# Layer 1 modulation row moved from the front stage into the projection, and attention values projected first

## The diff under test

`front` stops after layer 0's twelve blocks; its 16 spectrum units keep their turns. In `project`, GpSimd loads layer 1's twelve blocks into two buffers. VectorE sums each block over its eight parts in one of two totals, TensorE sums a total over the partitions with a vector of ones, and VectorE adds the bias; GpSimd stores the row. The values (v) are projected first, each tile's product behind that tile's transposes, and the row products stand behind products 7 to 18. The diff, cut:

```diff
+PROJECT_ORDER = (2, 0, 1, 3, 4)
-ALL_MOD_BLOCKS = 2 * MOD_BLOCKS
+LAST_TURN = 24
...
-            for b in range(4, ALL_MOD_BLOCKS + 2):
+            for b in range(4, MOD_BLOCKS + 2):
...
-            if b < ALL_MOD_BLOCKS:
+            if b < MOD_BLOCKS:
                 pe.wait_ge(m.front_landed[b % FRONT_RING], 16 * (b // FRONT_RING + 1))
...
+    first_row_after = 7
-    products = [(0, "q", f) for f in range(4)] + [(1, part, f) for f in range(4) for part in ("k", "kc")]
-    products += [(2, "v", t) for t in range(TT + CT)] + [(3, "u", t) for t in range(TT)] + [(4, "g", t) for t in range(TT)]
+    products = [(0, "v", t) for t in range(TT + CT)]
+    products += [(1, "q", f) for f in range(4)] + [(2, part, f) for f in range(4) for part in ("k", "kc")]
+    products += [(3, "u", t) for t in range(TT)] + [(4, "g", t) for t in range(TT)]
...
+        def _(pool):
+            for b in range(MOD_BLOCKS + 1):
+                if b < MOD_BLOCKS:
+                    if b >= 2:
+                        pool.wait_ge(m.mod_total_ready, b - 1)
+                    pool.dma_start(mod_ring[:, b % 2], modulation_block(a, 1, b)).then_inc(m.mod_block_landed[b % 2], 16)
+                if b >= 1:
+                    if b == 1:
+                        pool.dma_start(bias[:], a["mod_b"][1:2, 0:HALF]).then_inc(m.mod_bias1_landed, 16)
+                    pool.wait_ge(m.mod_row1_ready, b)
+                    pool.dma_start(m.mod_saved[:, (b - 1) * HALF:b * HALF], row[:]).then_inc(m.mod_row1_stored, 16)
+                    if b < MOD_BLOCKS:
+                        pool.dma_start(bias[:], a["mod_b"][1:2, b * HALF:(b + 1) * HALF]).then_inc(m.mod_bias1_landed, 16)
...
+            def add_block(b):
+                dve.wait_ge(m.mod_block_landed[b % 2], 16 * (b // 2 + 1))
+                if b >= 2:
+                    dve.wait_ge(m.mod_total_summed, b - 1)
+                out = total[:, b % 2, :]
+                for k in range(KT):
+                    w = mod_ring[:, b % 2, k, :]
+                    if k == 0:
+                        last = dve.tensor_scalar(out, w, m.cond_own[:, 0:1], None, ALU.mult)
+                    else:
+                        last = dve.scalar_tensor_tensor(out, w, m.cond_own[:, k:k + 1], out, ALU.mult, ALU.add)
+                    if k < KT - 1:
+                        m.vector.link(dve, last)
+                last.then_inc(m.mod_total_ready, 1)
+            def finish_row(b):
+                dve.wait_ge(m.mod_bias1_landed, 16 * (b + 1))
+                dve.wait_ge(m.mod_total_summed, b + 1)
+                if b >= 1:
+                    dve.wait_ge(m.mod_row1_stored, 16 * b)
+                is_scale = b * HALF // D in (1, 4)
+                dve.scalar_tensor_tensor(row[:], m.psum[0:1, row_bank, :], 1.0 if is_scale else 0.0, bias[:], ALU.add, ALU.add).then_inc(m.mod_row1_ready, 1)
+            dve.wait_ge(m.rows_transposed, m.turned_before + 2 * (TT + 1))
+            for b in range(MOD_BLOCKS + 1):
+                if b < MOD_BLOCKS:
+                    add_block(b)
+                if b >= 1:
+                    finish_row(b - 1)
...
-            pe.wait_ge(m.columns_ready, m.turned_before + 2 * (TT + CT))
+            turn(0)
             for i, (n, what, j) in enumerate(products):
+                if what == "v":
+                    if j + 1 < TT + CT:
+                        turn(j + 1)
+                    pe.wait_ge(m.columns_ready, m.turned_before + 2 * (j + 1))
...
+                b = i - first_row_after
+                if 0 <= b < MOD_BLOCKS:
+                    pe.wait_ge(m.mod_total_ready, b + 1)
+                    if b >= 1:
+                        pe.wait_ge(m.mod_row1_ready, b)
+                    pe.matmul(m.psum[0:1, row_bank, :], m.ones[:, 0:1], total[:, b % 2, :], start=True, stop=True).then_inc(m.mod_total_summed, 1)
```

More of the change, by code:

```diff
@@ L166, with modulation_block @@
 SPECTRUM_UNITS = 16
-def modulation_block(a, b):
-    return a["mod_w"][b // MOD_BLOCKS, b % MOD_BLOCKS]
+def modulation_block(a, layer, b):
+    return a["mod_w"][layer, b]
 def modulation_rows(b):
-    if b < MOD_BLOCKS:
-        return [(b + min(b, MOD_CTX_BLOCKS) + who, who) for who in range(2 if b < MOD_CTX_BLOCKS else 1)]
-    return [(b + MOD_CTX_BLOCKS, 0)]
+    return [(b + min(b, MOD_CTX_BLOCKS) + who, who) for who in range(2 if b < MOD_CTX_BLOCKS else 1)]
 def front(nc, m, a):
-    turns = range(ALL_MOD_BLOCKS + 1)
+    turns = range(LAST_TURN + 1)
     with ExitStack() as scope:
@@ L204, in front @@
         inv_l1 = m.xm[:, 0, :]
-        mod_row = m.xm[0:1, 1, :].rearrange("p (s n) -> p s n", s=2)
         highest = m.x[0:1, 0, :].rearrange("p (s n) -> p s n", s=2)
@@ L209, in load_weights @@
         def load_weights(sp, b):
-            sp.dma_start(ring[b % FRONT_RING], modulation_block(a, b)).then_inc(m.front_landed[b % FRONT_RING], 16)
+            sp.dma_start(ring[b % FRONT_RING], modulation_block(a, 0, b)).then_inc(m.front_landed[b % FRONT_RING], 16)
         def load_bias(sp, b):
[L213 to L218, removed]
+            source = a["mod_b"][0:1, b * HALF:(b + 1) * HALF]
+            sp.dma_start(bias[:, b % 2, :], source.to_broadcast([P, HALF])).then_inc(m.mod_bias_landed[b % 2], 16)
         @block.sync
@@ L237, in _ @@
                 sp.dma_start(decay[:, t, :], a["decay"][t * P:(t + 1) * P, :]).then_inc(m.decay_landed[t], 16)
-            for b in range(4, ALL_MOD_BLOCKS + 2):
+            for b in range(4, MOD_BLOCKS + 2):
                 for group_ready in m.mod_group_ready:
                     sp.wait_ge(group_ready, b - FRONT_RING + 1)
-                if b < ALL_MOD_BLOCKS:
+                if b < MOD_BLOCKS:
                     load_weights(sp, b)
                 else:
[L245 to L249, removed]
+                    n = b - MOD_BLOCKS
+                    load_block(m, sp, PROJECT_FIRST + n, a["ab_w_in"][PROJECT_ORDER[n]])
+                sp.wait_ge(m.mod_row_taken, modulation_rows(b - 4)[-1][0] + 1)
+                load_bias(sp, b - 2)
                 if b == 4:
@@ L257, in _ @@
                     sp.dma_start(decay[:, t % 2, :], a["decay"][t * P:(t + 1) * P, :]).then_inc(m.decay_landed[t % 2], 16)
[L258 to L268, removed]
+            sp.dma_start(m.ident[:], a["ident"]).then_inc(m.setup_landed, 16)
+            sp.dma_start(m.ranks[:], a["ranks"]).then_inc(m.setup_landed, 16)
+            sp.wait_ge(m.filter_ready, 4 * TT)
+            for t in range(1, TT):
+                sp.dma_start(m.x[:, t, :], a["x"][0, t * P:(t + 1) * P, :]).then_inc(m.setup_landed, 16)
+            sp.wait_ge(m.highest_stored, 32)
+            sp.dma_start(m.x[:, 0, :], a["x"][0, 0:P, :]).then_inc(m.setup_landed, 16)
         def modulation_tensor(pe, b):
-            if b < ALL_MOD_BLOCKS:
+            if b < MOD_BLOCKS:
                 pe.wait_ge(m.front_landed[b % FRONT_RING], 16 * (b // FRONT_RING + 1))
@@ L284, in modulation_broadcast @@
         def modulation_broadcast(pe, b):
-            if b >= 1:
+            if 1 <= b <= MOD_BLOCKS:
                 pe.wait_ge(m.mod_parts_taken, b)
@@ L291, in modulation_broadcast @@
                         pe.wait_ge(m.mod_row_taken, i - 1)
[L292 to L297, removed]
+                    pe.matmul(m.psum[:, 2 + i % 2, :], m.picks[:, who, :], parts[:, (b - 1) % 2, :], start=True, stop=True).then_inc(m.mod_row_ready, 1)
         def filter_tensor(pe, n):
@@ L360, in modulation_vector @@
         def modulation_vector(dve, n):
-            if n < ALL_MOD_BLOCKS:
+            if n < MOD_BLOCKS:
                 for group_ready in m.mod_group_ready:
@@ L366, in modulation_row_vector @@
         def modulation_row_vector(dve, n):
-            if n >= 1:
+            if 1 <= n <= MOD_BLOCKS:
                 b = n - 1
-                is_scale = (b % MOD_BLOCKS) * HALF // D in (1, 4)
-                cols = slice(b % MOD_BLOCKS * HALF, (b % MOD_BLOCKS + 1) * HALF)
+                is_scale = b * HALF // D in (1, 4)
+                cols = slice(b * HALF, (b + 1) * HALF)
                 dve.wait_ge(m.mod_bias_landed[b % 2], 16 * (b // 2 + 1))
@@ L373, in modulation_row_vector @@
                     dve.wait_ge(m.mod_row_ready, i + 1)
[L374 to L382, removed]
+                    out = m.mod[:, cols] if who == 0 else m.xm[:, 2:4, :].rearrange("p t d -> p (t d)")[:, cols]
+                    dve.scalar_tensor_tensor(out, m.psum[:, 2 + i % 2, :], 1.0 if is_scale else 0.0, bias[:, b % 2, :],
+                                             ALU.add, ALU.add).then_inc(m.mod_row_taken, 1)
         def filter_vector(dve, n):
@@ L443, in _ @@
                 modulation_row_vector(dve, n)
[L445 to L448, removed]
         def store_spectrum(act, i):
@@ L469, in _ @@
             act.activation(m.cond_silu[:, :, 0:2].rearrange("p k c -> p c k"), cond[:], ACT.Silu).then_inc(m.silu_done, 1)
+            act.activation(m.cond_own[:], cond[:, 0, :], ACT.Silu).then_inc(m.silu_own_done, 1)
```

(55 more changed lines are left out.)

## What the kernel has to compute

```python
for i in range(DEPTH):                                   # DEPTH = 2, D = 1024
    mod = (jax.nn.silu(c) @ mod_w[i] + mod_b[i])[:, None, :]   # mod_w[i] is 1024 x 6144
    sh1, sc1, g1, sh2, sc2, g2 = jnp.split(mod, 6, axis=-1)
    h = modulate(x, sh1, sc1)                            # x * (1 + scale) + shift, 512 rows
    if i % 2 == 0:
        h_ctx = modulate(ctx, csh1, csc1)                # 256 rows, from c_ctx
        y, _ = mixer_ab(h, h_ctx, ab_w_in[j], ...)       # p = h @ w_in: q, k, v, u, gv
    else:
        y = hyena(h, ...)                                # long convolution by a filter made from weights
    x = layer_norm(DN_ALPHA * x + g1 * y, ...)
    x = layer_norm(DN_ALPHA * x + g2 * peer(modulate(x, sh2, sc2), ...), ...)
```

## The kernel as it stood

| what | value |
|---|---|
| time, median of 3 runs | 3585.91 us (3581.87 to 3593.31) |
| time of the profiled execution | 3582.96 us |
| its span in the profile | 3580.9 us |
| mean granted TensorE clock | 0.969 |
| TensorE busy in the span | 3014.5 us (84%) |
| VectorE busy in the span | 2233.9 us (62%) |
| GpSimd busy in the span | 1313.4 us (37%) |
| first projection product starts | 215.66 us |
| last projection products end | 383.27 us (364.65 + 18.62) |

### Profiler output for the unedited kernel

How to read it: one execution, slowest core, us unless ns; L and a number is a source line. 1 busy time by engine, 2 the same in 40 slices (tenths; PEclk the granted TensorE clock), 3 DMA queues, 4 the chain that set the end, 5 groups by cost and what they waited for, 6 DMA issues and landing times. The chain is left out here.

```text
span 3580.9 us, 30190 instructions
## 1 busy us (share of the span) xinstructions
PE 3014.5 (84%) x7748; PEld 1312.2 (37%) x7748; DVE 2233.9 (62%) x5028; ACT 1038.2 (29%) x3111; POOL 1313.4 (37%) x1112
## 2 busy tenths in 40 slices
PE   7999899899997777777778989889998787778776
PEld 2344454344442232232223444334443232223222
DVE  4320568666666777676664366766666676667667
ACT  1011442233333333333331000333333333333332
POOL 0000323444444445544540000444444444554553
PEclk9999999999999999999999999899999999999999
DMA  8921217999999999999994112999999999999997
GB/s 341 381 87 51 88 71 296 421 421 421 418 421 420 416 393 422 422 410 422 422 422 172 71 59 94 388 421 421 422 416 421 416 399 422 422 422 412 422 422 329
DMA packets 173014, 1227.96 MB, mean 343 GB/s; under 512 B 20082, under 2 KB 22131, under 8 KB 32174
## 3 DMA queue, kind: packets, MB, share of 16 engines
q0 software_dynamic: 147456, 1073.81, 72.5%
q1 hardware_dynamic: 23122, 148.69, 10.8%
q10 hardware_dynamic: 2332, 4.22, 0.3%
HBM read 1220.32 MB, written 6.32 MB: 343 GB/s over the span
## 5 line engine op out<-in xcount | busy, mean ns | idle before, releaser
L1438 PE MATMUL psum<-weight_ring,ctx_cols 128*128 128x512 f32 x2048 | 960.6, 613 | 248.5 <-ACT ctx_cols L1314 248.3
L1181 DVE CUSTOM_DVE_ANT_0 weight_ring<-weight_ring,xm_rows 128x1024 f32<-128x1024 f32 x512 | 624.6, 1225 | 357.9 <-DMA weight_ring<-in_peer_uv,current 319.9
L1138 POOL DMA_INDIRECT weight_ring<-in_peer_uv,current x480 | 581.0, 1210 | 656.8 <-PE psum L1438 588.2
L1438 PEld LDWEIGHTS psum<-weight_ring,ctx_cols 128*128 128x128 f32 x2048 | 377.8, 193 | 795.6 <-ACT ctx_cols L1314 404.2
L1438 PE MATMUL psum<-mod_rows,ctx_cols 128*128 128x512 f32 x1024 | 508.8, 621 | 112.1 <-ACT ctx_cols L1314 112.1
L1306 ACT ACTIVATE dots<-dots 128x2 f32<-128x2 f32 x512 | 104.1, 203 | 1696.6 <-DVE dots L1181 1696.6
L1438 PE MATMUL psum<-rows_ring,ctx_cols 128*128 128x512 f32 x1024 | 497.9, 609 | 99.4 <-ACT ctx_cols L1314 99.3
L1181 DVE CUSTOM_DVE_ANT_0 rows_ring<-rows_ring,xm_rows 128x1024 f32<-128x1024 f32 x256 | 314.0, 1226 | 222.9 <-DMA rows_ring<-in_peer_uv,current 197.2
L1181 DVE CUSTOM_DVE_ANT_0 mod_rows<-mod_rows,xm_rows 128x1024 f32<-128x1024 f32 x256 | 313.9, 1226 | 212.9 <-DMA mod_rows<-in_peer_uv,current 196.8
L1138 POOL DMA_INDIRECT mod_rows<-in_peer_uv,current x240 | 292.2, 1218 | 324.4 <-PE psum L1438 285.9
L1138 POOL DMA_INDIRECT rows_ring<-in_peer_uv,current x240 | 286.4, 1193 | 288.2 <-PE psum L1438 255.1
(11 more groups left out here) (243 smaller groups left out, 2802.2 us busy)
## 6 DMA issues: line engine op xcount, KB each, us to landing
wq<-in_peer_wq SPq DMA_DIRECT2D x32, 1024.0 KB, 9.1
weight_ring<-in_mod_w SPq DMA_DIRECT2D x12, 2048.0 KB, 11.8
front_ring<-in_mod_w SPq DMA_DIRECT2D x12, 2048.0 KB, 12.0
weight_ring<-in_hy_w_in SPq DMA_DIRECT2D x6, 2048.0 KB, 7.5
weight_ring<-in_ab_w_in SPq DMA_DIRECT2D x5, 2048.0 KB, 7.5
weight_ring<-in_peer_uv,current POOLq DMA_INDIRECT x480, 12.3
spectrum_saved<-ctx_cols ACTq DMA_DIRECT2D x16, 256.0 KB, 8.0
weight_ring<-in_ab_w_out SPq DMA_DIRECT2D x2, 2048.0 KB, 8.1
```

The source lines that it names most:

```text
L1138: pool.indirect_dma_start(out=ring[slot], out_offset=None, in_=table, in_offset=bass.IndirectOffsetOnAxis(ap=index, axis=0)).then_inc(m.ro ...
L1181: dve.tensor_tensor_reduce(out=u, in0=u, in1=m.xm[:, t, :], scale=1.0, scalar=0.0, op0=ALU.mult, op1=ALU.add, accum_out=dots[:, n % RING:n ...
L1438: mm = pe.matmul(m.psum[:, 2 * (t % 2) + half, :], diagonal[:, slot, :], v_part[slot][:, half * HALF:(half + 1) * HALF], start=False, stop ...
```

## Forecast, written ahead of the run

It took GpSimd's and VectorE's chain of load, sum and row in the projection as the bound, with TensorE waiting: 3585.9 - 36 - 5 + 97 + 7 = 3649 us, range 3624 to 3678 us.

## On the chip

New time over old: 1.0191, so slower.

With the change the kernel takes 3653.95 us (3647.04 to 3657.39) where it took 3586.4 us: the ratio is 1.0191, with a 95% interval of 1.0174 to 1.0209, 67.5 us slower by the medians. The profiled execution took 3647.04 us, with a span of 3645.2 us.

The account below looks back on a forecast made before the run.

Parts of the forecast that it names:

- The front gives back about 36 us: Front stage: twelve blocks leave a busy TensorE, each about 1.9 us at full clock plus a 1.0 us row broadcast; about 36 us.
- Values first saves 5 us: Start of the projection: value products start after the first transposed tile, only one tile being waited for; some 5 us saved.
- A turn of 16 us, ten times: Projection, blocks 2 to 11: load 7.5 us, VectorE's sum 5.3 and closing 0.68, GpSimd's issuing about 2.5; 160 us in all.
- TensorE has 63 us of products to do meanwhile, and loses 97 us, and 7 us more at the end: Projection: products 8 to 18 fill 63 of 160 us; some 97 lost, about 7 more for last row's product and lower clock.
- The way to the other side, a load one block ahead, at 3557 us: Projection: with loads a block ahead TensorE stays the limit, paying only twelve 1.0 us row products; 3557 us; faster: chance 0.05.
- The step that failed: Stages behind the projection: the prediction gave them no term, so their length was taken as unchanged.

## Looking back

### Why the prediction was right, and what it missed

The main cause of the slowdown is a ring of waits in the projection: GpSimd issues the load of block b+1 only after row b-1 is made, VectorE makes row b-1 only behind the sum of block b, and block b had to be loaded first. Loads and sums alternate, though there are two buffers, and TensorE stands idle for it. With the load issued ahead of the wait for the row, and nothing else changed, the kernel took 3573.22 us in place of 3653.95 us: 81 us less, more than the 67.5 us that the change had lost.

- **The front gives back about 36 us.** Right in kind, low in size: the projection starts 41.6 us earlier. TensorE's products by the modulation weights took 58.4 us in the front and now take 27.5 us, 2.6 us for each block that left, and the row sums that left 12.5 us; the forecast had taken about 2 us a block, its value at full clock.
- **Values first saves 5 us.** Right in kind, a little low: the first product stands 10.1 us closer to the stage's start, and four of the six tiles' transposes, 0.87 us each, now lie between products, which leaves 6.6 us.
- **A turn of 16 us, ten times.** Right: turns took 15.65 us in the trace, 16.0 us on average from block 2 to block 11. Three terms were off and nearly cancelled: the sum took 6.0 us and not 5.3 us, since an operation of it lasts 0.75 us, and GpSimd's three issues 1.5 us (0.49, 0.48 and 0.56 us) and not 2.5 us. The load took 7.9 us, its own issue included, and not 7.5 us. With one of eight parts summed, a turn fell to 10.5 us and the time by 58 us, so sum and load do follow each other.
- **TensorE has 63 us of products to do meanwhile, and loses 97 us, and 7 us more at the end.** Right: without the row's work in the projection the kernel takes 3548.93 us, so the ring and the row products cost 105 us, forecast 104 us. The trace agrees: TensorE waits 70.0 us for rows, its row products take 19.8 us, and the projection's products 11.6 us more than before. The lower clock cost little. Between 250 and 350 us, where TensorE stood idle 5 to 10 us before each row product, the granted clock averages 0.76, between its levels of 1.2 and 2.4 GHz, and the row product took 1.86 us in place of 1.02 us; that lies beneath the waits, as the sum and the load set the turn. The seven products behind the last row, which wait for nothing, took 50.25 us, against 48.33 us in the kernel with the load ahead of the wait.
- **The way to the other side, a load one block ahead, at 3557 us.** The mechanism was right, the size was not: with the load issued ahead of the wait for the row the kernel took 3573.22 us. GpSimd still waits for row b-1 before it issues load b+2, so the same chain of load, sum, row and store remains, 15.6 us long, but for two blocks: 7.8 us a turn, or 8.3 us on average with the longer first ones. A product of TensorE with its row product takes 8.0 us, and 4.6 us for the narrow products of kc. TensorE waits 7.8 us in all for rows, and its products end 23.3 us ahead of the kernel before, where the forecast had 28.5 us. The other 11 us of the 16 us that the forecast was too low lie behind the projection or between executions: the one traced is the fastest of ten, at 3563.26 us.
- **The step that failed is one that the sum did not state: that the stages behind the projection stay as long as they are.** They are 11.2 us longer in the profiles of before and after, which hides that the front gave back 5.6 us more than forecast; the forecast of 3649 us came as near as it did because the two partly cancel. About 5 us of it are explained: the change moves the gather buffers of the expert stages by 32 bytes, and that move alone, in the kernel before, cost 0.15% (0.04% to 0.26%). The profiles bear this size out: in all five with the 32 bytes (the change, its three variants and the kernel before with them) both expert stages are longer than before, by 5.6 us together on average. The other 6 us or so are not settled. In these five profiles the mixing took 107.7 to 112.3 us and the convolution 289.3 to 295.1 us, with the same code and the same buffer addresses in those stages, so a few microseconds may be scatter of single executions; that was not tried.

The expert stages are bound by transfers at a ceiling of 421 GB/s, which the forecast never looked at since the diff does not touch them. With the buffers on a multiple of 256 bytes the ceiling is 427 GB/s, and the kernel before takes 3548.48 us, the whole change 3612.42 us.

### What to carry to other kernels

A second buffer gives no overlap when the engine that issues the loads also waits, between two loads, for something made from the newer one: walk each engine's instructions in order and look for a closed ring of waits before pricing load and work as overlapped, and put the next load ahead of that wait. Here that did not open the ring: it spread it over two blocks, and a turn fell from 15.65 to 8.3 us on average. When a tensor is added, however small, look up where the buffers behind it now start; 64 bytes were worth 36 us here, more than half of what the whole change cost. Time moved off a full engine is only a gain if the stage that takes it has an idle engine for it and waits that let the work run beside the rest.

### What the runs showed of the hardware

- The start of the buffers in memory sets the rate of the expert stages' transfers. Most of these are gathers (1074 of the kernel's 1228 MB); that it is the gathers' own destination is argued from this share, as every buffer behind the added bytes moved with them. Each gather brings 128 rows of 8 KB, into eight buffers of which six stand behind the moved address. At 192 or 224 bytes past a multiple of 256 they ran at 420 to 422 GB/s, on a multiple at 427 to 428 GB/s (1.4% more), and the layer 0 expert stage took 1386.6 and 1390.2 us against 1369.0 us. The Trainium skill, in "DMA: Bandwidth & Descriptors", section "How a descriptor splits into AXI transactions", states that a transaction must start on a 256-byte boundary, and that a descriptor that does not start on one pays for the unused 32-byte beats ahead of its start. It says so of bytes that are fetched; here it is the place where the rows are written that moved, and that the rule holds there too is an assumption. By that, as an estimate, an 8 KB row of 256 beats pays 6 more at 192 and 7 more at 224 bytes, 2.3% and 2.7%, or 1.8% and 2.1% over all eight buffers; the traces agree in direction and in the order of 0, 192, 224, with 1.3% and 1.5% on the stage. A multiple of 64 is not enough, as 192 is one; whether a multiple of 128 would do was not tried.
- A 2 MB load issued by GpSimd landed after 7.9 us in the projection, and its issue took GpSimd 0.56 us. The Trainium skill, in "DMA: Bandwidth & Descriptors", section "Anatomy of one DMA — SWDGE (gpsimd) path", gives 2.0 us plus the bytes at 436 GB/s, as an estimate 6.8 us; the measurement is 1.1 us more.
- An operation of VectorE on 512 fp32 columns with a scalar per partition and two tensors from SBUF took 0.75 us; on a single partition, with a constant scalar and one input from the matmul's memory (PSUM), 0.67 us.
